# One kernel for two transformer blocks: first tile rounded in halves, idle products between pieces, last expert load split, several vector operations moved to other places or engines

**Profiler page.** The page is one execution under the profiler, slowest core; times in us unless marked ns, Lnnn a source line. Parts: engine busy times, 40 slices in busy tenths (PEclk is TensorE's granted clock), DMA queues, the critical chain, the costliest instruction groups (busy, mean ns, idle before and its releaser), DMA issues.

```text
span 1574.1 us, 18728 instructions
## 1 busy us (share of the span) xinstructions
PE 1221.9 (78%) x8200; PEld 746.1 (47%) x8200; DVE 556.5 (35%) x807; ACT 419.7 (27%) x540; POOL 29.7 (2%) x37
## 2 busy tenths in 40 slices
PE   4999999998756666656656656666657899999998
PEld 1877899943212112111111111112112679999997
DVE  3788776421101101101101101101101497776566
ACT  3665656222100000000000000000000454367544
POOL 0012000000000000000000000000000000000000
PEclk8999999999688778888888878778877999999999
DMA  9645859499999999999999999999999745455551
GB/s 364 211 154 194 314 200 336 155 392 428 420 428 428 428 428 427 427 428 428 428 428 428 428 426 428 428 428 427 428 428 427 281 134 162 160 186 181 181 184 47
DMA packets 118576, 520.92 MB, mean 331 GB/s; under 512 B 7248, under 2 KB 85072, under 8 KB 90720
## 3 DMA queue, kind: packets, MB, share of 16 engines
q1 hardware_dynamic: 118352, 519.64, 82.2%
q10 hardware_dynamic: 144, 0.09, 0.0%
HBM read 518.66 MB, written 1.05 MB: 330 GB/s over the span
## 4 chain that ended last, share of the span: by engine, by line
DMA 51%; PE 38%; DVE 5%; ACT 3%; issue 2%; SPq 1%; DVEq 0%; ACTq 0%
DMA pair<-in_wu 21%; PE B L1606 15%; DMA pair<-in_wd 15%; DMA pair<-in_wg 14%; PE B L1610 7%; PE B L1966 4%; PE B L2006 2%; DVE wslot_r L918 1%; DMA wslot<-in_w_in 1%; PE B L1696 1%; PE B L1948 1%; ACT whi L500 1%; PE B L1582 1%; PE B L1908 1%; PE B L1933 1%
## 5 line engine op out<-in xcount | busy, mean ns | idle before, releaser
L1966 PE MATMUL B<-pair,xs 128*32 128x512 f32 x2048 | 320.9, 756 | 196.7 <-DMA pair<-in_wu 126.3
L1966 PEld LDWEIGHTS B<-pair,xs 128*32 128x32 f32 x2048 | 63.9, 124 | 418.5 <-issue 187.2
L2006 PE MATMUL B<-pair,hidT 128*32 128x512 f32 x1008 | 169.7, 807 | 102.4 <-DMA pair<-in_wd 94.8
L2006 PEld LDWEIGHTS B<-pair,hidT 128*32 128x32 f32 x1008 | 32.5, 131 | 220.8 <-DMA pair<-in_wd 144.9
L918 DVE TENSOR_TENSOR wslot_r<-wslot,whj 128x2048 fp32r<-128x2048 f32 x52 | 118.8, 2288 | 35.3 <-ACT whj L500 35.3
L500 ACT ACTIVATE whj<-wslot 128x2048 fp32r<-128x2048 f32 x52 | 99.4, 1913 | 93.8 <-PE B L1610 88.0
L1606 PE MATMUL B<-hnh,whj 128*128 128x256 f32 x496 | 122.7, 285 | 0.0
L1606 PE MATMUL B<-hn_r,whj 128*128 128x256 f32 x496 | 121.6, 283 | 0.0
L1221 DVE SCALAR_TENSOR_TENSOR x<-B,mod,x 128x256 f32<-128x256 f32 x128 | 55.9, 479 | 163.9 <-PE B L1948 163.9
L1248 DVE COPY ye<-B 128x512 f32<-128x512 f32 x16 | 11.1, 692 | 289.2 <-PE B L2006 289.2
L1241 DVE TENSOR_TENSOR hid<-sgm,B 128x512 f32<-128x512 f32 x16 | 11.0, 687 | 259.4 <-PE B L1966 259.4
(11 more groups left out here) (461 smaller groups left out, 1837.2 us busy)
## 6 DMA issues: line engine op xcount, KB each, us to landing
pair<-in_wg SPq DMA_DIRECT2D x64, 2048.0 KB, 41.5
pair<-in_wu SPq DMA_DIRECT2D x64, 2048.0 KB, 41.0
pair<-in_wd SPq DMA_DIRECT2D x63, 2048.0 KB, 40.6
wslot<-in_w_in SPq DMA_DIRECT2D x58, 1024.0 KB, 5.1
aslot<-in_ada_w SPq DMA_DIRECT2D x20, 1024.0 KB, 7.4
wslot<-in_ada_w SPq DMA_DIRECT2D x4, 1024.0 KB, 9.4
wslot<-in_w_out SPq DMA_DIRECT2D x4, 1024.0 KB, 6.7
wslot<-in_wa SPq DMA_DIRECT2D x4, 1024.0 KB, 5.1
```

The lines of the kernel that those rows point to most:

```text
L1966: mm = e.matmul(B[b][32 * j:32 * j + 32, :], XS[x // 8][:, k, 32 * (x % 8):32 * (x % 8) + 32], tile_at_page(t)[:, 512 * j:512 * j + 512], ...
L2006: mm = e.matmul(B[3 + db][32 * c:32 * c + 32, :], hidT[:, 128 * c + 32 * j:128 * c + 32 * j + 32], v2(tile_at_page(t + c // 2))[:, c % 2, ...
```

**Old kernel.**

- time, median of 3 runs: 1577.47 us (1575.51 to 1578.64)
- time of the profiled execution: 1575.93 us
- its span: 1574.1 us
- TensorE busy: 1221.9 us (78%), 8200 products
- VectorE busy: 556.5 us (35%)
- ScalarE busy: 419.7 us (27%)
- GpSimd busy: 29.7 us (2%)
- chain that ended last: DMA 51%, PE 38%, DVE 5%, ACT 3%, issue 2%
- HBM read: 518.66 MB, 330 GB/s over the span

**Reference program.**

```python
def adaln(cond, w, b):                      # six modulation vectors, for x and for the context
    m = jax.nn.silu(cond) @ w + b
def first_block(...):
    h_ctx = modulate(rmsnorm(ctx, norm_mix_w[l]), csh_m, csc_m)
    s_f, s_b = final states of the scans over the context      # k, decay and v of the context
    h = modulate(rmsnorm(x, norm_mix_w[l]), sh_m, sc_m)
    pl = split_in(h @ w_in[l])              # q, two gates, v, g, u, sv, two branch gates
    y, _, _ = token_mixer(pl, ..., s_f, s_b, n_sgu_lat)
    x = x + g_m * y
    h2 = modulate(rmsnorm(x, norm_ffn_w[l]), sh_f, sc_f)
    x = x + g_f * moe_expert_choice(h2, ...)
    return rmsnorm(x, final_norm_w)
def moe_expert_choice(h, router_w, w_gate, w_up, w_down):
    aff = softmax(h @ router_w); gate, idx = lax.top_k(swapaxes(aff, 1, 2), 32)
    xs = h[bidx, idx]                       # 16 experts x 32 tokens
    hid = silu(xs @ w_gate) * (xs @ w_up)   # 1024 x 2048 weights of each expert
    ye = (hid @ w_down) * gate[..., None]   # 2048 x 1024
    return zeros_like(h).at[bidx, idx].add(ye)
def second_block(...):
    h = rms_norm(x, norm_mix_g[i])
    q, k, v, z_a, gk_low, cb, cc, xc, z_c, g_a, g_c = split(h @ w_in[i])
    gk = log_sigmoid(gk_low @ w_gk2[i] + b_gk[i]) / 16
    o = gla_chunked(q, k, v, gk)            # chunks of 64
    ...
    x = x + merged @ w_out[i]
    x = x + sigmoid(rms_norm(x, norm_ple_g[i]) @ w_ple_gate[i]) * (p[i] @ w_ple_proj[i])
    return rms_norm(x, norm_final_g)
```

**Patch.** It does the following:

- At the start ScalarE rounds tile 0 in two halves, the second after two blocks of the activations; TensorE does 3 to 5 products of the identity after each of the pieces 4 to 7 and 9 more after the rows are turned.
- The second factor of level 1 of the scan is formed on VectorE, after the first of level 0, instead of on GpSimd.
- ScalarE copies three of the four value blocks out of PSUM a level earlier, and TensorE waits for the fourth only ahead of the products for the states, behind the transposes.
- The last 2 MB of expert weights come in two loads of 1 MB, and TensorE takes the first eight of the sixteen products from the first; the last expert's result is copied and scattered in halves; the six products of the identity behind the last scatter are gone; tile `SECOND` is rounded in halves.
- In the second block two `lo` come earlier on VectorE, and the zeros of `PT2` are written by GpSimd instead of VectorE.
- At the end ScalarE applies the final norm's weights to four of the eight blocks, and VectorE multiplies those by the norm two blocks at a time.

```diff
...
         scat_bank = lambda x, q: (5, 6, 0, 4)[q] if x == NE - 1 else 5 + q % 2
-        l_vec, l_x, l_c, l_id, l_msk, l_iot, l_wst, l_bsb, l_wr, l_gw, l_gk, l_pp, l_pT = (
-            signal(n, 16) for n in ("l_vec", "l_x", "l_ctx", "l_id", "l_msk", "l_iota", "l_wst", "l_bsb", "l_wr", "l_gkw", "l_wgk", "l_wpp", "l_pT"))
+        l_vec, l_x, l_c, l_id, l_msk, l_iot, l_wst, l_bsb, l_wr, l_gw, l_gk, l_pp, l_pT, l_last = (
+            signal(n, 16) for n in ("l_vec", "l_x", "l_ctx", "l_id", "l_msk", "l_iota", "l_wst", "l_bsb", "l_wr", "l_gkw", "l_wgk", "l_wpp", "l_pT", "l_last_down"))
         landed = [signal(f"landed{i}", 16) for i in range(BASE + MORE + AUX + 2)]
         stored = signal("stored", 16)
         tile_at = lambda n: landed[tile_slot(n)].at("w", n)
...
                     e.dma_start(apart[0], expert_src(t)[:, 0:SLOT]).then_inc(*landed[APART]())
                     e.dma_start(apart[1], expert_src(t)[:, SLOT:2 * SLOT]).then_inc(*landed[APART]("expert", t))
                     return
+                if t == 24 * NE - 2:
+                    e.dma_start(pairs[tile_page(t)][:, 0:SLOT], expert_src(t)[:, 0:SLOT]).then_inc(*l_last())
+                    e.dma_start(pairs[tile_page(t)][:, SLOT:2 * SLOT], expert_src(t)[:, SLOT:2 * SLOT]).then_inc(*landed[tile_page(t)]("expert", t + 1))
+                    return
                 e.dma_start(pairs[tile_page(t)], expert_src(t)).then_inc(*landed[tile_page(t)]("expert", t))
             def later(j):
...
                 e.activation(hi_b, src[:, 4:8, :], ACT.Square).then_inc(*a_step("squares", which))
             e.wait_ge(*p_sum.at("mix"))
             rstd(tmp[0], B[7], D, "mix")
-            hi(0)
+            def first_hi(i):
+                e.wait_ge(*tile_at(0))
+                e.activation(hi_(0)[:, 1024 * i:1024 * i + 1024], raw(0)[:, 1024 * i:1024 * i + 1024], ACT.Copy).then_inc(*(a_hi(0) if i else a_hi("first half of all")))
+            first_hi(0)
             def rounded_h(which, k):
                 r = slice(256 - 256 * which, 512 - 256 * which)
                 e.wait_ge(*v_h.at("normed", which, k))
                 e.activation(HTh[:, k, r], HT[:, k, r], ACT.Identity, bias=mod[:, k, which:which + 1], scale=swm[:, k, which:which + 1]).then_inc(*a_h(which, k))
-            e.wait_ge(*v_step.at("swm"))
+            e.wait_ge(*v_step.at("swm", 0))
             for k in range(8):
+                if k == 2:
+                    first_hi(1)
                 rounded_h(0, k)
                 if k < 4:
                     r = slice(256, 512)
                     e.activation(HT[:, k, r], HT[:, k, r], ACT.Identity, bias=mod[:, k, 0:1], scale=swm[:, k, 0:1]).then_inc(*a_h("h", k))
             hi(1)
+            e.wait_ge(*v_step.at("swm", 1))
             for k in range(8):
                 rounded_h(1, k)
             hi(2)
...
                     return
                 e.wait_ge(*v_lvl.at(li))
                 e.activation(K0, K0, ACT.Exp).then_inc(*a_lvl("k", li))
-                e.wait_ge(*g_lvl.at(li))
+                e.wait_ge(*(v_lvl.at("q", 1) if li == 1 else g_lvl.at(li)))
                 e.activation(Q0, Q0, ACT.Exp).then_inc(*a_lvl("q", li))
-            def values():
-                for i in range(4):
+            def values(which):
+                for i in which:
                     e.wait_ge(*p_proj.at("v", i))
                     e.activation((vc, vx)[i // 2][:, i % 2, :], B_of["v", i], ACT.Copy).then_inc(*a_left("v", i))
...
             def work(li):
                 if li < 2:
                     if li == 1:
-                        values()
+                        values((3,))
                         states()
                     hi(NO["V", li] + 3)
+                    if li == 0:
+                        values(range(3))
                 elif li < 4:
                     hh = li - 2
                     for i in range(2):
...
                     e.wait_ge(*l_gw.at())
                     e.activation(gkh_, gkw0, ACT.Copy).then_inc(*a_h("gkw"))
                 e.wait_ge(*p_exp.at("tile", 24 * x + 23))
-                e.activation(YE[:, 0:512], B[3], ACT.Copy).then_inc(*a_moe("y", x))
-            hi(SECOND)
+                if x == NE - 1:
+                    e.activation(YE[:, 0:256], B[3][:, 0:256], ACT.Copy).then_inc(*a_moe("y first", x))
+                    e.activation(YE[:, 256:512], B[3][:, 256:512], ACT.Copy).then_inc(*a_moe("y", x))
+                else:
+                    e.activation(YE[:, 0:512], B[3], ACT.Copy).then_inc(*a_moe("y", x))
+            e.wait_ge(*tile_at(SECOND))
+            e.wait_ge(*p_exp.at("tile", 24 * NE - 9))
+            e.activation(hi_(SECOND)[:, 0:1024], raw(SECOND)[:, 0:1024], ACT.Copy).then_inc(*a_hi("first half"))
             for k in range(8):
+                if k == 2:
+                    e.activation(hi_(SECOND)[:, 1024:2048], raw(SECOND)[:, 1024:2048], ACT.Copy).then_inc(*a_hi(SECOND))
                 e.wait_ge(*v_x.at("moe", k))
                 e.activation(YH[:, k, :], XX[:, k, :], ACT.Identity, scale=swf[:, k:k + 1]).then_inc(*a_h("y", k))
             hi(SECOND + 1)
...
                 e.wait_ge(*v_x.at("last", k - 6))
                 e.activation(sqb[:, k, :], XX[:, k, :], ACT.Square).then_inc(*a_step("fin", k))
+            def weighted(c):
+                for k in (2 * c, 2 * c + 1):
+                    e.activation(MG2[:, k, :], XX[:, k, :], ACT.Identity, scale=vc_("nfin", k)).then_inc(*a_step("weighted", k))
             sigmoid(tp2[0], "ple", 0)
             sigmoid(tp2[1], "ple", 1)
             squares_of(0)
+            weighted(0)
             sigmoid(tp2[0], "ple", 2)
             sigmoid(tp2[4][:, 0:256], "last", 0)
             squares_of(1)
...
             sigmoid(tp2[5][:, 0:256], "last", 1)
             square_of(6)
             square_of(7)
+            weighted(1)
             e.wait_ge(*p_sum.at("fin"))
             rstd(rt3, B[5][:, 0:256], D, "fin")
...
             nb = vc_("nmix", 0, 8).rearrange("p (k o) -> p k o", o=1).broadcast_to([128, 8, 2])
             e.wait_ge(*v_mid.at("mod", 0, 1))
             for r in range(2):
-                e.scalar_tensor_tensor(swm[:, :, r], mod[:, 8:16, r], 1.0, nb[:, :, r], ALU.add, ALU.mult).then_inc(*(v_step("swm") if r else v_step()))
+                e.scalar_tensor_tensor(swm[:, :, r], mod[:, 8:16, r], 1.0, nb[:, :, r], ALU.add, ALU.mult).then_inc(*v_step("swm", r))
             def lo(n):
...
                     e.wait_ge(*a_h.at("h", k))
                 e.tensor_tensor(HTl[:, k, r], h, HTh[:, k, r].bitcast(F32), ALU.subtract).then_inc(*v_h("lo", which, k))
-            e.wait_ge(*v_step.at("swm"))
+            e.wait_ge(*v_step.at("swm", 1))
             for k in range(8):
                 if k == 3:
                     lo(0)
...
                 rb = B_[:, :, 1, 0:1].broadcast_to([128, n, s])
                 e.tensor_tensor(K_[:, :, 0, :], rf, F_[:, :, 0, :], ALU.subtract).then_inc(*v_step())
                 e.tensor_tensor(K_[:, :, 1, :], rb, B_[:, :, 1, :], ALU.subtract).then_inc(*v_lvl(li))
+                if li == 0:
+                    s1 = LEVELS[1]
+                    F1, B1, Q1 = split(bf, s1), split(bb, s1), split(MQ, s1)
+                    n1 = 1024 // (2 * s1)
+                    e.tensor_tensor(Q1[:, :, 1, :], F1[:, :, 1, :], F1[:, :, 0, s1 - 1:s1].broadcast_to([128, n1, s1]), ALU.subtract).then_inc(*v_step())
+                    e.tensor_tensor(Q1[:, :, 0, :], B1[:, :, 0, :], B1[:, :, 1, 0:1].broadcast_to([128, n1, s1]), ALU.subtract).then_inc(*v_lvl("q", 1))
                 if rest is not None:
                     lo(rest)
                 e.wait_ge(*a_lvl.at("k", li))
...
                 if x == 1:
                     e.tensor_tensor(swf, vc_("fnw", 0, 8), vc_("nm2", 0, 8), ALU.mult).then_inc(*v_step("swf"))
                 e.wait_ge(*p_exp.at("tile", 24 * x + 23))
-                e.tensor_copy(YE[:, 512:1024], B[4]).then_inc(*v_moe("y", x))
+                if x == NE - 1:
+                    e.tensor_copy(YE[:, 512:768], B[4][:, 0:256]).then_inc(*v_moe("y first", x))
+                    e.tensor_copy(YE[:, 768:1024], B[4][:, 256:512]).then_inc(*v_moe("y", x))
+                else:
+                    e.tensor_copy(YE[:, 512:1024], B[4]).then_inc(*v_moe("y", x))
             add_up(NE - 1)
             y_lo(7)
             lo(SECOND)
...
                 e.wait_ge(*a_h.at("hn", k))
                 e.tensor_tensor(HNl[:, k, :], HN[:, k, :], HNh[:, k, :].bitcast(F32), ALU.subtract).then_inc(*v_h("hn", k))
+            lo(NO["k2", 0] + 3)
             e.wait_ge(*v_step.at("b2", 3))
             elements2(128)
             scaled2("k2", 1, k2, 1.0)
-            lo(NO["k2", 0] + 3)
             products2(128)
-            e.memset(PT2, 0.0).then_inc(*v_step("PT2"))
+            lo(NO["v2", 0] + 2)
             for k in range(4):
                 normed2(k)
             elements2(64)
-            lo(NO["v2", 0] + 2)
             for k in range(4):
```

(48 more changed lines are left out.)

**Outcome.** About level: a run takes 0.22% less time than it did.

The changed kernel takes 1572.95 us (median of 19 runs, 1571.81 to 1574.71) against 1577.07 us before (19 runs beside them). The ratio is 0.9978, with a 95% interval of 0.9972 to 0.9984: 0.22% faster, or 3.5 us by the ratio (4.1 us between the medians). The profiled execution's span is 1570.8 us against 1574.1 us, 3.3 us less. The forecast was 1574.6 us within 1571.8 to 1577.0 us, with "within 0.2%" a little ahead of "faster"; the measured gain lies just beyond 0.2%, and its interval reaches to both sides of it.

The account below looks back on a forecast made before the run. The prediction took a serial chain of waits as the bound, gains ahead of the expert stream shifting it too. 0.8 + 1.8 - 0.3 + 0.3 = 2.6 us, plus 0.3 us, gave 1574.6 us, range 1571.8 to 1577.0 us.

Parts of the forecast that it names:

- Rounding tile 0 in halves and the idle products at the start give nothing: At the start: no gain, as ScalarE's work before its third block is unchanged and a faster TensorE would wait for VectorE.
- 0.8 us from moving level 1's differences off GpSimd: Scan level 0: VectorE's second difference takes about 0.7 us alone instead of 1.55 us, some 0.8 us ahead of TensorE's scores.
- Copying the values early adds little: Ahead of the transposes: little gain, as TensorE is busy with the adaLN piece from 127.21 us for 1.92 us.
- 0.3 us for shorter pauses and a higher clock: Added to the sum of the parts: 0.3 us for shorter pauses and a higher TensorE clock behind them.
- 1.8 us at the last expert, by the split load and without the idle products behind the scatter: Last expert: 0.95 us from products moved ahead, 1.50 us of idle products gone, about 0.65 us taken back by SECOND's rest.
- A loss of 0.3 us at the second block's second scores: Second block: earlier `lo` fills the 1.51 us wait, but VectorE and ScalarE reach the second scores later, losing 0.3 us.
- 0.3 us at the end, by fewer operations of VectorE behind the last norm: At the end: four of eight operations of 3.26 us become two, 0.4 us, less 0.1 us for ScalarE's added work.
- The prediction's case for a larger gain: Second block: the 1.51 us wait and the one ahead close, giving about 1572.5 us; chance of "faster" 0.45.

**Why the prediction was right in its range and off in three terms.**

The main cause of the outcome: the time fell by 0.22% because the path ahead of the expert stream became shorter by 2.6 us (early copies of the values 1.75 us, level 1 of the scan off GpSimd 0.87 us), the last expert's end by 1.6 us and the last scaling by 0.4 us, of which the second block gave 1.1 us back (0.6 us by the new order of VectorE's work, net of the zeros moved to GpSimd, and 0.5 us by a lower clock of TensorE in the profiled execution). The copies alone, added to the old kernel, gave a ratio of 0.9990 (0.9981 to 0.9999); taken out of the changed one, they brought a TensorE wait of 1.67 us. The forecast was 2.9 us (1574.6 us), from a sum whose terms are judged one by one here.

- **Rounding tile 0 in halves and the idle products at the start give nothing: right.** VectorE's rest of tile 0 starts at 38.38 us instead of 38.42 us, and with this part undone the kernel takes 1572.89 us, against 1572.95 us with it (each on its own chip, both at a ratio of 0.9978 to the old kernel). ScalarE has the same work ahead of the third block in either order. The mean granted clock from 24 to 37 us was 1.00 with the idle products, 0.89 in the old kernel and 0.76 with the part undone, but in the 10 us behind it was 0.66, 0.61 and 0.57. TensorE's gain there ended in waits for VectorE of 1.19 and 1.32 us.

- **0.8 us from moving level 1's differences off GpSimd: right.** VectorE's second difference of level 0 took 0.68 us instead of 1.55 us, and with level 1 back on GpSimd the transposes for the states came 0.88 us later, counted from the first difference. The Trainium skill, "SBUF — State Buffer", section "Who interferes with whom", says that a VectorE instruction with two SBUF inputs contends with a GpSimd instruction that reads SBUF. By that rule, the trace agrees: 1.55 us beside GpSimd, 0.68 us alone.

- **"Copying the values early adds little": wrong.** The step was argued from one row, that TensorE is busy with a piece of the adaLN product up to the transposes for the states. It was, from 127.21 us to 129.13 us, but ScalarE's last copy, which the transposes also waited for, ended at 129.16 us: two paths ended there within 0.1 us, and only one of them was looked at. The second was then the binding one whenever TensorE was faster. With idle products in the old kernel that kept TensorE's clock up ahead of the first scores, TensorE waited 1.08 us for that copy and the kernel gained nothing (ratio 1.0003, 0.9994 to 1.0012). The term was sized near 0 and measures 1.75 us.

- **0.3 us for shorter pauses and a higher clock: not seen as a gain of its own.** In the old kernel's profile the mean granted clock from 110 to 120 us was 0.83, after a pause of 2.39 us, and sixteen scores took 2.81 us; in the changed one it was 1.00, and they took 2.05 us. From the first scores to the piece of the adaLN ahead of the transposes it was 11.90 us in the one and 10.32 us in the other, which looks like a cause of 1.6 us. But the sizes of the two moves add up in four kernels, and raising the clock alone gave nothing. The clock's fall hid behind the copy in the old kernel. That it was absent at the first scores in every other profile here, also behind pauses of 1.77 and 2.08 us, is a necessary part of the gain from the copies: at the lower level TensorE itself would be ready only at about 129.1 us. The Trainium skill, "TensorE: Matmul & The Clock Gate", section "What's actually happening", calls the number of slow products at the start of a kernel "run-variable". These falls are later in the kernel, but they vary too: at the second scores, behind the same pause of 2.42 to 2.44 us, five profiles show two falls and three without one. Whether the 2.39 us pause or such variation brought the fall in the old kernel stays open.

- **1.8 us at the last expert, by the split load and without the idle products behind the scatter: right, in sum and in parts.** The lead over the old kernel grew from 2.52 us to 4.16 us, by 1.64 us. The split load gave 0.86 us up to the scatter (forecast 0.95), the removed idle products 1.45 us up to the first product of q2 (forecast 1.50), and 0.67 us went back on the way to the next tile (forecast 0.65), with 0.29 us of it as a wait for the rest of tile SECOND. With the whole part undone the stretch from the last load to the gate products was 1.64 us longer. The split's share depends on TensorE being ready ahead of the last load: in two of five profiles with the split it was not, and the split gave nothing there.

- **A loss of 0.3 us at the second block's second scores, because the exponentials come behind a rest (`lo`) on VectorE: right in its mechanism, mis-sized.** It measures 1.12 us. The wait of 1.51 us was to be filled by the earlier rest, but moving the zeros off VectorE closes it without that: in the changed kernel with the rests put back in their old order, the wait of 0.64 us alone was left. The new order closed that one and opened one of 2.42 us at the second scores; behind that pause the sixteen small scores took 1.97 us instead of 1.15 us, with a mean granted clock of 0.91 over the 20 us around them. The pause comes from the order: with the rests put back and the zeros left on GpSimd there was none, and the kernel took 1569.70 us, a ratio of 0.9956 (0.9944 to 0.9969). The lower clock does not come with it each time: in three other kernels with the new order and the same pause it stayed at 1.00, and the loss there was 0.58 to 0.60 us.

- **0.3 us at the end, by fewer operations of VectorE behind the last norm: right in size.** The last scaling took 2.88 us instead of 3.26 us, and the expected 0.1 us of delay by ScalarE's added work did not show: the norm started 3.04 us earlier and the scaling 3.05 us. No run undoes this part alone, but in all nine profiles it is 269.2 us from the first product of cc to the scaling, and the scaling takes 3.25 or 3.26 us in the three without the part and 2.88 us in the others.

Measured, the terms are 2.59 us at the transposes, 1.64 us, -1.12 us and 0.39 us, less 0.07 us in the expert stream: the 3.43 us of lead at the end of the last scaling. A missing term of 1.75 us stood against a loss taken 0.8 us too small and 0.3 us counted for the clock, and that kept the time near the forecast: the total is closer than its terms, by luck. The prediction's case for a larger gain was that the 1.51 us wait and the one ahead of it would both close, for about 1572.5 us. Both closed and the time is near that number, but not for that reason, as a pause of 2.42 us took their place and the copies of the values made up for it.

**What to carry to other kernels.**

Where two engines' work ends at a wait within 0.1 us, the profile names one releaser and the other is the limit of every gain; look up both ends ahead of a join before a term is set to zero, and check it against what happens when the named engine is faster. An instruction put earlier on a full engine to fill another engine's wait must not stand ahead of the one that feeds a third: here two `lo` of 2.2 us each, put ahead of such operations, cost 2.4 us, while taking 1.76 us of zeros off the same engine gave 1.84 us by itself. Undo such changes one by one: of the six parts here one gives nothing and one loses time by one of its two halves, inside a sum that is faster. And read one kernel's stretch in several profiles where they exist: a fall of TensorE's clock in one execution looks like a cost of the edit.

**What the runs showed of the hardware.**

The idle products that keep TensorE's granted clock up are only worth their time where the products behind them set the end. Sixteen scores took 2.81 us after a pause of 2.39 us in one profile, 2.05 us after pauses of 2.08 and 1.77 us in two others, and 1.95 us right behind idle products. The length of the pause does not settle it: behind pauses of 2.42 to 2.44 us the sixteen scores of 128x64 took 1.97 us in one profile and 1.15 us in four.

Where VectorE's product of 128x512 and GpSimd's difference of the same size ran at once at the next levels of the scan, either of them could be the slow one: in the changed kernel VectorE took 1.57 us and GpSimd 2.16 us, with the start undone VectorE took 0.69 us and GpSimd 4.50 us (its spans are rough). The first row is of the changed kernel, the other two of the one with the start undone:

```profile
117.73 1.57 DVE L1046 TENSOR_TENSOR MK<-kf,MK 128x512 f32<-128x512 f32 x1
...
117.39 0.69 DVE L1038 TENSOR_TENSOR MK<-kf,MK 128x512 f32<-128x512 f32 x1
...
116.26 4.50 POOL L1581 TENSOR_TENSOR EQ<-bf 128x512 f32<-128x512 f32 x1 [6.90 <-PE B L1736]
```

The zeros of `PT2`, 128x2048 elements, took 1.76 us on VectorE in the old kernel and 1.80 us on GpSimd in the changed one, where nothing waited for them.
